# Dependence-free matmuls of ones in TensorE's waits, in a two-layer decoder trunk

## The edit

A helper issues `n` matmuls of a 128x128 bf16 tile of ones with 512 columns of ones into PSUM bank 3; nothing reads the result. It is called at seven places, each ahead of a wait: once after the first tile's transposes (4), at the last tile before routing (12), ahead of `picks` (20), ahead of `coded` (20), ahead of the first gathered rows (30), after `moe_done` (45), and ahead of the last tile that goes to layer 1 (12). Ahead of the two bursts of 12, TensorE waits until the tile that lay in the bank has been read.

```diff
+            def keep_busy(n):
+
+                for _ in range(n):
+                    mm(ps[:, 3, :].rearrange("p (a b) -> p a b", a=4), ones[:], ones[:].unsqueeze(1).broadcast_to([P, 4, P]),
+                       start=True, stop=True)
+
+            def tiles_read(name, i):
+                pe.wait_ge(tr_a, TR[name, i] + 1)
+                pe.wait_ge(tr_v, TR[name, i] + 1)
+
...
                 transpose_tile("x0", i, X[:, i, :])
+                if i == 0:
+                    keep_busy(4)
...
                         if step and n == 0:
+                            if step == NT:
+                                tiles_read(name, NT - 3)
+                                keep_busy(12)
                             pe.wait_ge(ln_done, LN[l, 1] + step)
                             transpose_tile(name, step - 1, X[:, step - 1, :])
...
+                keep_busy(20)
                 pe.wait_ge(picks, l + 1)
...
                 last.then_inc(ranked, 1)
+                keep_busy(20)
                 pe.wait_ge(coded, l + 1)
...
                 last.then_inc(unit_ps, 1)
+                keep_busy(30)
...
                 pe.wait_ge(moe_done[l], 1)
-
+                keep_busy(45)
...
                 if l == 0:
+                    tiles_read("x3a", NT - 3)
+                    keep_busy(12)
                     next_layer(NT - 1)
```

## The computation

```python
for i in range(DEPTH):
    mix = chunked_gmlp(...) if i % 2 == 0 else dsa_attention(...)
    x = _layer_norm(ALPHA * x + mix, ln1_g[i], ln1_b[i])
    ffn = hier_moe(x, r_wg[i], r_bg[i], r_we[i], r_be[i], e_w_in[i], e_w_out[i])
    x = _layer_norm(ALPHA * x + ffn, ln2_g[i], ln2_b[i])
    x = x + (p[i] @ ple_w[i]) * jax.nn.sigmoid(x @ ple_gw[i] + ple_gb[i])
```

## The kernel as it stood

| | |
|---|---|
| time, median of 3 | 1163.84 us (1163.61 to 1163.95) |
| the profiled execution's own time, and its span | 1155.52 us, 1153.5 us |
| mean granted TensorE clock | 0.938 of full |
| PE busy | 973.2 us, 84% of the span |
| DVE, ACT, POOL busy | 460.4, 318.0, 237.6 us |
| chain that ended last | PE 53%, DMA 30%, DVE 10% |
| of it waits for the experts' weights in | 27% |

### One profiled run, no edit

One profiled execution on the slowest core, in us unless ns is written; L12 is line 12 of the kernel. 1 busy time (PEld: TensorE's weight loads), 2 busy tenths in 40 slices (PEclk: granted clock), 3 DMA queues, 4 the chain that ended last, 5 costly groups with the idle time before them and its releaser, 6 DMA issues.

```text
span 1153.5 us, 14824 instructions
## 1 busy us (share of the span) xinstructions
PE 973.2 (84%) x5700; PEld 652.9 (57%) x5700; DVE 460.4 (40%) x859; ACT 318.0 (28%) x569; POOL 237.6 (21%) x332
## 2 busy tenths in 40 slices
PE   7999982797889887797999989893597988887788
PEld 6786872454445443476868556783354544444376
DVE  3458645021111111774459977646121111111583
ACT  3422211221212122413351355320122222222511
POOL 0001012242323211144100000012242222321135
PEclk9999995799989999898999999995699999999989
DMA  9533029899999999427322300009899999999701
GB/s 349 186 106 149 38 90 416 280 381 386 380 397 391 394 401 394 170 82 235 116 73 74 109 1 1 19 37 368 313 376 385 393 389 392 379 397 403 268 19 55
DMA packets 63723, 282.39 MB, mean 245 GB/s; under 512 B 17072, under 2 KB 20272, under 8 KB 47280
## 3 DMA queue, kind: packets, MB, share of 16 engines
q1 hardware_dynamic: 45952, 254.85, 57.5%
q0 software_dynamic: 11392, 21.00, 5.4%
q10 hardware_dynamic: 6320, 5.71, 1.5%
HBM read 275.23 MB, written 23.07 MB: 259 GB/s over the span
## 4 chain that ended last, share of the span: by engine, by line
PE 53%; DMA 30%; DVE 10%; issue 2%; ACT 2%; POOL 1%; ACTq 1%; SPq 0%; POOLq 0%; DVEq 0%
DMA wa<-in_e_w_in 27%; PE ps L1178 9%; PE ps L1066 9%; PE ps L1068 9%; PE ps L1067 8%; PE ps L1192 5%; PE ps L1045 2%; PE ps L1170 2%; DMA B<-x_rows,idx_tok 2%; DVE wa_r L1500 1%; PE ps L1019 1%; PE ps L1052 1%; PE ps L961 1%; POOL scale L578 1%; PE ps L986 1%
## 5 line engine op out<-in xcount | busy, mean ns | idle before, releaser
L1178 PE MATMUL ps<-wa,XT 128*64 128x256 f32 x1920 | 241.9, 409 | 65.8 <-DMA wa<-in_e_w_in 63.4
L1178 PEld LDWEIGHTS ps<-wa,XT 128*64 128x64 f32 x1920 | 146.8, 147 | 180.6 <-DMA wa<-in_e_w_in 73.1
L1574 DVE TENSOR_TENSOR XT<-XT,ps 128x128 f32<-128x128 f32 x64 | 18.4, 288 | 381.3 <-ACT XT L856 381.3
L1192 PE MATMUL ps<-wb,XT 128*64 128x512 f32 x480 | 115.8, 604 | 0.0
L578 POOL TENSOR_TENSOR scale<-scale,minus_half 128x1 f32<-128x1 f32 x20 | 30.4, 1522 | 369.4 <-DVE scale L1508 369.4
L1068 PE MATMUL ps<-wb_r,XT_r 128*128 128x512 f32 x256 | 101.7, 397 | 0.0
L852 ACT ACTIVATE XT<-ps 128x256 f32<-128x256 f32 x64 | 24.6, 384 | 276.9 <-PE ps L1178 276.9
L1577 DVE COPY B<-ps 64x512 f32<-64x512 f32 x64 | 44.4, 694 | 76.7 <-PE ps L1192 76.7
L1500 DVE TENSOR_TENSOR wa_r<-wa,wb_r 128x1024 fp32r<-128x1024 f32 x56 | 66.3, 1220 | 19.1 <-ACT wb_r L753 19.1
L621 POOL DMA_INDIRECT y_rows<-B,sts x60 | 56.0, 933 | 49.5 <-POOL sts L652 48.3
L1170 PE MATMUL ps<-ident,B 64*128 64x64 f32 x512 | 46.1, 231 | 22.9 <-DMA B<-x_rows,idx_tok 22.9
(11 more groups left out here) (229 smaller groups left out, 1584.1 us busy)
## 6 DMA issues: line engine op xcount, KB each, us to landing
wa<-in_e_w_in SPq DMA_DIRECT2D x60, 2048.0 KB, 27.3
wb<-in_e_w_out SPq DMA_DIRECT2D x60, 1024.0 KB, 22.0
wa<-in_ple_gw SPq DMA_DIRECT2D x4, 2048.0 KB, 27.1
wa<-y_rows SPq DMA_DIRECT2D x8, 1024.0 KB, 8.0
wa<-in_a_w_in SPq DMA_DIRECT2D x3, 2048.0 KB, 15.1
wa<-in_b_w_in SPq DMA_DIRECT2D x3, 2048.0 KB, 7.9
wa<-in_a_w_out SPq DMA_DIRECT2D x2, 2048.0 KB, 9.1
x_rows<-C ACTq DMA_DIRECT2D x8, 512.0 KB, 2.8
```

Source lines behind the costliest of these rows:

```text
L1178: last = mm(ps[n * BLK:(n + 1) * BLK, 2 + k, 0:FF], XGT[k][:, c, :], tile[:, c, n * FF:(n + 1) * FF], start=(c == 0), stop=(c == KD - 1))
L1192: last = mm(ps[n * BLK:(n + 1) * BLK, 4 + 2 * k + n, :], HT[k][:, c, :], tile[:, c, n * BANK:(n + 1) * BANK], start=(c == 0), stop=(c == 1))
```

## Timing with the edit

The edit cost 0.85% of the run time.

The changed kernel takes 1172.2 us (1170.55 to 1174.34, five runs), the kernel before 1163.84 us (1160.48 to 1166.12); the ratio is 1.0085, with a 95% interval of 1.0067 to 1.0103. The change costs about 0.85%, slower as forecast, but three times as much as forecast (2.8 us), and just outside the range.

What follows compares the result with a forecast made beforehand. It took half-clock TensorE work at each expert stage's start and the wait for the first normalized tile after it as bounds: 12 us lost minus 9 us gained, 3 us slower, 1166.6 us, range 1160.5 to 1172 us.

Steps and rivals of the forecast that it cites:

- the sign: Whole kernel: slower by 3 us, at 1166.6 us; chances 0.52 slower, 0.25 within 0.2%, 0.23 faster.
- 12 us lost: After the expert stage: the 45 matmuls delay the first normalized tile's transposes, twice 5.9 us.
- 9 us gained: Routing and first expert at a held-up clock: 3.5 us per layer, plus 2 us at the other tiles.
- The burst's own length: After the expert stage: the burst takes 9.8 us, as 46 matmuls of 512 columns fill 10.00 us at full clock.
- the burst's start: After the expert stage: not before the embedding products end at 475.37 us, so it ends near 485.2 us or later.
- a first gate product at full clock: After the expert stage: a fast first product gives back little of the delay, since VectorE's chain sets the later tiles.
- The first expert's part: Start of each expert stage: full clock would save 2.5 us on its products; only partly counted, within 3.5 us per layer.
- the 2 us: Last tile before layer 1 and the first tiles: 2 us gained from the clock held up.
- The router at the last tile: Before routing: full clock halves transposes (1.94 us) and router matmuls (3.60 us), saving about 0.9 and 1.8 us.
- two to four: Behind a burst: a new idle of two to four microseconds can drop the clock again, so gains were discounted.

## Review

### Why the forecast had the sign and missed the size

The forecast was 1166.6 us, 12 us lost less 9 us gained, with a range of 1160.5 to 1172 us; the kernel took 1172.2 us.

**What bounds the time where the change acts.** The forecast put the loss at one place: the burst of 45 matmuls behind the expert stage is longer than the wait it stands in, and since TensorE runs in program order, the transposes of the first normalized tile come late. This is the main cause of the measured outcome. With the two bursts of 45 removed the changed kernel took 1157.6 instead of 1172.2 us, 14.6 us less and faster than the kernel before; with the two bursts alone added, the kernel before took 1177.8 instead of 1164.0 us. With 8 matmuls in place of 45, which fit the wait, it took 1155.1 us. The other six places together made the kernel faster; whether one of them alone costs something was not tried.

**The size of the loss: 12 us forecast, 13.8 and 14.6 us measured.** The burst's own length was right: 9.8 us from the rate of other matmuls of 512 columns, 9.89 us in the trace, which is 216 ns from start to start (9.89 less the last one's 0.38, over 44). This agrees with what the Trainium skill says in "TensorE: Matmul & The Clock Gate", section "Wait — 56ns, not 53.3ns?": 215.7 ns for 512 columns at the full clock. The step that failed is the burst's start. The forecast let the burst begin when the embedding products, TensorE's work ahead of it, end, at 475.37 us in the kernel before ("485.2 us or later" for the burst's end, but the sum took nearly the "485.2": 5.9 us late in each layer). Between the two TensorE waits until ScalarE has read the last product (0.64 us after its end in layer 0), has a value to load and branches to take, and the burst began 2.08 us behind the products in layer 0 and 1.72 us in layer 1. So the transposes moved from 4.13 to 11.80 us behind the embedding products, 7.7 us late, and in layer 1 from 4.01 to 11.45 us, 7.4 us late: 15.1 us in all, where 12 were put down. These rows show both parts:

```profile
461.16 14.00 PE L1181 MATMUL ps<-C 128*128 128x512 f32 x32 [0.74 <-ACT C L728]
477.24 9.89 PE L1052 MATMUL ps<-ones 128*128 128x512 bf16 x45 [2.08 <-issue]
486.96 1.04 PE L1045 MATMUL ps<-ident,X 128*128 128x128 f32 x8
```

In the kernel before that time had been hidden in TensorE's wait of 4.13 us, which the profile put down wholly to VectorE. Room for a filler is the wait less what the engine itself has yet to do in it: about 2 us here, which 8 matmuls (1.90 us) fill.

**That the loss would not be made good.** The forecast held that a first gate product at full clock gives back little, as VectorE's chain sets the later tiles. Right: the second tile's transposes came 10.67 us behind the first's, against 11.07 us before, so 0.4 us came back of 7.7. And the delay reached the end. From the end of layer 0's embedding products to the last tile's transposes for layer 1 the changed kernel took 73.39 us and the same kernel without the bursts of 45 took 66.67 us; from the end of layer 1's to the end of the kernel 72.22 and 64.32 us. That is 6.7 and 7.9 us, together 14.6 us, as much as the medians differ. The transposes for layer 1 in the changed kernel (embedding products until 475.16 us):

```profile
548.55 1.09 PE L1045 MATMUL ps<-ident,X 128*128 128x128 f32 x8 [2.52 <-POOL X L702]
```

and without the bursts of 45 (embedding products until 475.29 us)

```profile
541.96 1.09 PE L1045 MATMUL ps<-ident,X 128*128 128x128 f32 x8 [2.52 <-POOL X L702]
```

**The gain: 9 us forecast, 6.4 us measured** (the changed kernel without the bursts of 45, 1157.6 us, against the kernel before, 1164.0 us; 5.0 to 8.8 us by the interval of the ratio). The forecast took 3.5 us in each layer for the router and the first expert together, and 2 us for the tiles before layer 1 and at the start. The first expert's part and the 2 us failed.

- The router at the last tile: the transposes and the router matmuls went from 1.94 and 3.60 us to 1.09 and 1.95 us in layer 0, 2.5 us, the full price of the half clock, and in layer 1 from 1.97 and 3.60 us to 1.09 and 1.95 us, again 2.5 us. In this trace the term was right; with 8 matmuls in place of the 45 the trace shows the router at 3.60 us in both layers in spite of the same burst ahead of it, so the term does not come in every execution.
- The first expert: the forecast discounted it but still counted part of it, and there was none in the changed kernel. Its 32 products took 6.37 us (before: 6.15) in layer 0 and 5.98 us (before: 5.14) in layer 1. The kernel before with only the bursts of 45, whose code is the same up to here in layer 0, took 6.48 us there. The burst ahead of the gathered rows ended 4.63 and 2.82 us before they came, and the clock was at half again (0.50 in the first 3.6 us of the products). With the bursts lengthened until 1.5 us of idle time remained, the products took 3.67 us, the DMA engines stayed 1.02 busy between 206 and 216 us instead of 0.90, and the kernel took 1154.6 us, 3.0 us less than with the short bursts (both without the 45).
- The last tile before layer 1: its transposes went from 1.97 to 1.09 us, but then TensorE waits 2.70 us for VectorE (2.68 us before), and the first products of layer 1 began at half clock as before, so that most of the 2 us put down for it and for the first tiles did not come. What the burst of 4 at the start gains does not stand out of the scatter: at the transposes near 134 us the four traces with it stand at 134.60 to 134.76 us, the two without at 133.88 and 135.80 us.

Where the rest of the 6.4 us lies the traces don't show. The first expert of layer 0 ended 1.7 us earlier than before (213.71 against 215.37 us), and the last products out of that layer started only 0.2 us earlier (454.80 against 455.00 us). But the kernel before with only the bursts of 45, which runs the same code up to there, started them at 458.16 us, 3.2 us later than the kernel before: two executions of the same code differ here by more than the gain that is looked for.

**The sum.** 14.6 us lost and 6.4 us gained make 8.2 us, but both are differences to the same run, so this is no check. The loss measured on the kernel before, 13.8 us, less 6.4 us makes 7.4 us; measured were 8.4 us between the medians, or 9.9 us by the ratio of 1.0085. The forecast had 12 and 9. Both terms erred in the same direction, by 1.8 to 2.6 us each, which put the time just above the range's upper edge.

### What to carry to other kernels

A filler on an engine that runs in program order is free only up to the release of the next real instruction: take the wait's length, subtract the waits, loads and branches that the engine still has in it (1.7 to 2.1 us of 4.0 to 4.1 us here), and stay under the shortest case. A filler that ends too early can be worthless as well: 30 matmuls that ended 4.6 us before the work left it at 6.37 us, 48 that ended 1.5 us before it brought it to 3.67 us; check the duration of that work, not the mean clock, which rose here from 0.938 to 0.961 while the kernel got 0.85% slower. Judge such bursts one by one: here one place of seven cost more than the other six gained.

### What the runs showed of the hardware

The clock fell after idle times of about 2 us, and not always after the same. The forecast reasoned with 3.8 us, the wait ahead of the last tile's transposes, and reckoned that two to four might do it. In the kernel before 2.42 us did:

```profile
482.98 0.79 PE L1066 MATMUL ps<-wb_r,B_r 128*128 128x512 f32 x1 [2.42 <-DVE XT_r L1494]
```

The granted clock was 0.50 from 483.5 to 487 us (1.2 GHz) and 1.00 from 488 to 490 us (2.4 GHz). In the changed kernel's attention stage the transposes behind 1.93 us of idle time ran in part at half clock (granted 0.62 from 724.1 to 727.1 us):

```profile
724.12 3.04 PE L1011 MATMUL ps<-ident,C 128*128 128x128 f32 x16 [1.93 <-DVE C L1387]
```

where the kernel before had the full clock behind the same idle time (the same line in its timeline):

```profile
716.56 1.97 PE L1011 MATMUL ps<-ident,C 128*128 128x128 f32 x16 [1.94 <-DVE C L1367]
```

All other traces show 3.03 to 3.49 us there. And a burst can itself run partly at half clock: in the changed kernel the 20 matmuls ahead of the expert choice took 4.48 us in layer 0 and 6.17 us in layer 1, behind idle times of 1.23 and 0.83 us in both. It is not the code that decides: without the bursts of 45 the same 20 matmuls of layer 0, behind the same idle times, took 6.17 us. The Trainium skill, "TensorE: Matmul & The Clock Gate", Part 1, says that the default state is throttled and activity releases the throttle. The rows above agree with it as far as they go: half clock stands behind idle time, and it ended while TensorE was busy, as between 487 and 488 us above. What decides between two equal idle times was not tried here.
